# New tokens' inputs loaded during cache compression, and the sample step's window loads, exponential and products reordered

### What is the reference?

```python
# per sample: compressed scores pick blocks; selected, window and compressed outputs are added
o_c, p_c = cmp_branch(q, join_pad(past_kc, kc), join_pad(past_vc, vc), pos_s, cmp_pe, w_cmp, k_norm, rel_bias)
idx = select_blocks(p_c, pos_s)                       # 8 blocks of 64: first, last two, best five
o_s = sel_branch(q, join_pad(past_ks, ks), join_pad(past_vs, vs), pos_s, idx, rel_bias)
kw_all = jnp.concatenate([win[:, :, 0], kw], axis=1)  # 511 kept rows and the new one
vw_all = jnp.concatenate([win[:, :, 1], vw], axis=1)
o_w = win_attend(q, pos_s, kw_all, vw_all, k_pos, rel_bias)
o_att = gates[0] * o_c + gates[1] * o_s + gates[2] * o_w
```

### Which lines change?

In `compress`, GpSimd issues ten loads of the new tokens' inputs ahead of its second round of pages; after its last pages it clears the tiles and pads the queries. `prompt_keys` loses these loads, memsets and copies, does the new values' transposes and the importance product ahead of the prompt's transposes, and alternates DVE's copies with the picks. In `sample`, keys and values of the window have a semaphore each; the last 127 value rows come in loads of 112 and 15; the window's exponential stands behind all of ScalarE's direct loads; the compressed products come first on TensorE; and the window value products stand on both sides of the selected scores, six samples ahead and two behind.

```diff
@@ compress
+        def new_inputs(pool):
+            ld(t["q_new"][:], d["qT"][:, :, col].rearrange("r p n -> p r n"))
+            ld(t["near"][:], ...)
+            ld(t["pack"][:], d["rank_consts"])
+            ld(t["pages_int"][:], ...)
+            for k, v in enumerate(("vs", "vw")):
+                ld(t["v_new_T"][:, k], d["kvT"][KVROW[v], :, col])
+            for k in range(3):
+                ld(t["gr"][:, k:k + 1], ...)
+            ld(t["half_row"][:], d["half_row"])
...
                 pool.dma_start(t["band"][:], src).then_inc(s_band, 16)
+                new_inputs(pool)
                 with pool.Fori(0, NIT - 1) as i:
                     load_pages(pool, 2, i + 1)
...
+                pool.wait_ge(s_nl, 16 * N_NEW)
@@ prompt_keys, tensor
-                pe.wait_ge(s_qz, 2 * NB)
                 for b in range(NB):
                     mm = pe.matmul(psC[:], qz[:, b], ...)
                 mm.then_inc(s_mm, 1)
+                for k in range(2):
+                    mm = pe.transpose(psN[:, k], vn[:, k], t["ident"][:])
+                mm.then_inc(s_mm, 1)
+                pe.wait_ge(s_dv, dv_at["pair_sum"])
+                pe.matmul(psI[:], own4, junk[:], start=True, stop=True).then_inc(s_mm, 1)
                 pe.wait_ge(s_v, 32)
@@ prompt_keys, vector
-                for q in range(2, 8):
-                    copy_v(q)
...
+                for q in range(8):
+                    copy_v(q)
+                    if q < 5:
+                        step(f"pick{q}", ...)
+                    if q == 5:
...
@@ sample, scalar
                     if b == 0:
-                        for y in range(4):
-                            n = 127 if y == 3 else 128
-                            act.dma_start(wv[0:n, :, y], ...).then_inc(s_wl, 16)
-                    if b == 1:
-                        exp("win", 0)
+                        for y, a, n in ((0, 0, 128), (1, 0, 128), (2, 0, 128), (3, 0, 112), (3, 112, 15)):
+                            act.dma_start(wv[a:a + n, :, y], ...).then_inc(s_wv, 16)
+                exp("win", 0)
                 exp("sel", 1)
@@ sample, tensor
+                pe.wait_ge(s_z, 2)
+                pe.matmul(psA[:], t["ident"][:], none[:], start=True, stop=False)
...
                 pe.wait_ge(s_dv, dv_at["new_kw"])
...
+                pe.wait_ge(s_wv, 16 * 5)
+                for b in range(NB - 2):
+                    window_values(b)
+                pe.wait_ge(s_dv, dv_at["new_ks"])
                 for i, b in enumerate(LANDING):
...
+                for b in range(NB - 2, NB):
+                    window_values(b)
@@ sample, vector
-                dve.wait_ge(s_wl, 16 * 5)
+                dve.wait_ge(s_wl, 16)
                 step("new_kw", dve.tensor_copy(wk[:, :, 511], t["kwn"][:]))
```

More of the change, by code:

```diff
@@ L473, in compress @@
         PIECES = [(0, NCP)] + [(NCP + 256 * i, 256) for i in range(NIT)]
+        N_NEW = 10
+        s_nl = ctx.enter_context(nc.semaphore("cp_new_inputs_loaded"))
+        s_new = ctx.enter_context(nc.semaphore("cp_new_cleared"))
+        def new_inputs(pool):
+            col = slice(SEQ, NTOK)
+            ld = lambda a, b: pool.dma_start(a, b).then_inc(s_nl, 16)
+            ld(t["q_new"][:], d["qT"][:, :, col].rearrange("r p n -> p r n"))
+            ld(t["near"][:], bass.AP(tensor=d["line"].tensor, offset=512, ap=[[0, NB], [LINEW, NH], [1, 129]]))
+            ld(t["pack"][:], d["rank_consts"])
+            ld(t["pages_int"][:], bass.AP(tensor=d["page_table"].tensor, offset=0, ap=[[NPAGE, NB], [0, NH], [1, NPAGE]]))
+            for k, v in enumerate(("vs", "vw")):
+                ld(t["v_new_T"][:, k], d["kvT"][KVROW[v], :, col])
+            with nc.allow_non_contiguous_dma(reason="a few values per row"):
+                for k in range(3):
+                    ld(t["gr"][:, k:k + 1], bass.AP(tensor=d["gT"].tensor, offset=NH * k * NTOK + SEQ, ap=[[1, NB], [NTOK, NH], [1, 1]]))
+                ld(t["half_row"][:], d["half_row"])
         SHARES = ((0, 12, 6), (12, 12, 6), (24, 8, 8))
@@ L508, in _ @@
                 pool.dma_start(t["band"][:], src).then_inc(s_band, 16)
+                new_inputs(pool)
                 with pool.Fori(0, NIT - 1) as i:
                     load_pages(pool, 2, i + 1)
+                own = Own(pool)
+                own(pool.memset(t["bias_cmp"][:, 0:252], 0.0), s_new, 1)
+                own(pool.memset(t["bias_sel"][:, 0:64], NEG), s_new, 1)
+                own(pool.memset(t["bias_sel"][:, 64:128], 0.0), s_new, 1)
+                own(pool.memset(t["qz"][:], 0.0), s_new, 1)
+                pool.wait_ge(s_nl, 16 * N_NEW)
+                for g in range(2):
+                    r = slice(64 * g, 64 * g + 64)
+                    for b in range(NB):
+                        a = NH * b + 4 * g
+                        pool.tensor_copy(t["qz"][r, b, a:a + 4], t["q_new"][r, :, b])
+                pool.tensor_copy(t["bias_cmp"][:, 252:256], t["near"][:, 31:128:32])
+                pool.tensor_copy(t["bias_sel"][:, 0:1], t["near"][:, 128:129])
+                pool.tensor_copy(t["bias_sel"][:, 128:192], t["near"][:, 64:128])
             @block.sync
@@ L679, in prompt_keys @@
         psN = psJ[0:NB, 64:320].rearrange("p (k n) -> p k n", k=2)
-        vn = sb("v_new_T", [128, 2, NB])
-        qn, pack = sb("q_new", [128, 4, NB]), sb("rank_consts", [ROWS, PACKED])
+        pack, half_row, bias_c, pti, vn = t["pack"], t["half_row"], t["bias_cmp"], t["pages_int"], t["v_new_T"]
         iota, own4, lead, mine = (pack[:, a:a + n] for a, n in ((0, 128), (128, ROWS), (128 + ROWS, 128), (256 + ROWS, NB)))
-        half_row = sb("half_row", [128, 1])
-        bias_c, p = sb("bias_cmp", [ROWS, 256]), sb("rows_cmp", [ROWS, 256])
-        pti, pb2 = sb("pages_int", [ROWS, NPAGE], I32), sb("phys_block", [ROWS, NPAGE, 2])
+        p, pb2 = sb("rows_cmp", [ROWS, 256]), sb("phys_block", [ROWS, NPAGE, 2])
         imp, junk = sb("importance", [ROWS, 128]), sb("picked", [ROWS, 128])
@@ L692, in prompt_keys @@
             "v_loaded", "k_loaded", "v_transposed", "v_copied", "cleared", "gates_loaded", "gates_transposed", "tri_loaded"))
[L693 to L698, removed]
+        s_mm, s_dv, s_ac, s_l = (sem(n) for n in ("rank_products", "rank_steps", "rank_exp", "later_inputs_loaded"))
+        DV = ["s_cmp", "nm_cmp", "c_v_new", "rec_cmp", "p_cmp", "pair_sum", "pages_f", "even", "odd", "gated_cmp", "imp", "top", "index",
+              "float", "plus_one", "pick0", "pick1", "pick2", "pick3", "pick4", "ph1", "ph2", "phys_own", "c_pT_cmp", "rows"]
         dv_at = {n: i + 1 for i, n in enumerate(DV)}
-        PE = ["R_cmp", "imp", "v_new", "pT_cmp", "rows"]
+        PE = ["R_cmp", "v_new", "imp", "pT_cmp", "rows"]
         pe_at = {n: i + 1 for i, n in enumerate(PE)}
@@ L748, in _ @@
                     mm.then_inc(s_t, 1)
-                    if q == 1:
-                        pe.wait_ge(s_dv, dv_at["pair_sum"])
-                        pe.matmul(psI[:], own4, junk[:], start=True, stop=True).then_inc(s_mm, 1)
                 pe.wait_ge(s_g, 16)
@@ L755, in _ @@
                 mm.then_inc(s_gt, 1)
[L756 to L759, removed]
                 pe.wait_ge(s_dv, dv_at["gated_cmp"])
@@ L768, in _ @@
             def _(act):
[L769 to L782, removed]
+                ld = lambda a, b: act.dma_start(a, b).then_inc(s_l, 16)
+                ld(t["bias_win"][:], line(129, [1, 512]))
+                ld(t["ksn"][:], d["kvT"][KVROW["ks"], :, col])
+                ld(t["kwn"][:], d["kvT"][KVROW["kw"], :, col])
                 act.wait_ge(s_dv, dv_at["nm_cmp"])
@@ L807, in _ @@
                 dve.tensor_copy(t["cband"][:, :, 56:64], t["band"][:, :, 415:415 + 32 * 7 + 1:32])
-                dve.wait_ge(s_c, 16 * 6)
-                dve.wait_ge(s_bc, 1)
                 dve.wait_ge(s_mm, pe_at["R_cmp"])
@@ L812, in _ @@
                 step("nm_cmp", dve.tensor_reduce(mx[:], p[:], X, ALU.max, negate=True))
+                dve.wait_ge(s_mm, pe_at["v_new"])
+                step("c_v_new", dve.tensor_copy(t["v_new"][:], psN))
                 dve.wait_ge(s_ac, 1)
@@ L817, in _ @@
                 step("pair_sum", dve.scalar_tensor_tensor(junk[:], pv[:, :, 0], 1.0, pv[:, :, 1], ALU.mult, ALU.add))
-                copy_v(0)
-                copy_v(1)
                 step("pages_f", dve.tensor_copy(pb2[:, :, 1], pti[:]))
@@ L827, in _ @@
                 step("index", dve.max_index(idx[:], top[:], imp[:, 1:127]))
-                for q in range(2, 8):
-                    copy_v(q)
                 step("float", dve.tensor_copy(idf[:], idx[:]))
                 step("plus_one", dve.tensor_scalar(idf[:], idf[:], 1.0, None, ALU.add))
-                dve.wait_ge(s_mm, pe_at["v_new"])
-                step("c_v_new", dve.tensor_copy(t["v_new"][:], psN))
                 blocks = pb2[:].rearrange("p a b -> p (a b)")
[L835 to L842, removed]
+                for q in range(8):
+                    copy_v(q)
```

(44 more changed lines are left out.)

### What did one profiled run look like?

The page is one execution under the profiler, slowest core; times in us unless marked ns, Lnnn a source line. Parts: engine busy times, 40 slices in busy tenths (PEclk is TensorE's granted clock), DMA queues, the critical chain, the costliest instruction groups (busy, mean ns, idle before and its releaser), DMA issues. The chain is left out here.

```text
span 4123.7 us, 63576 instructions
## 1 busy us (share of the span) xinstructions
PE 3732.4 (91%) x23087; PEld 3138.0 (76%) x23087; DVE 1555.3 (38%) x3862; ACT 941.6 (23%) x2029; POOL 915.1 (22%) x1145
## 2 busy tenths in 40 slices
PE   7999998655789999995689999999999999999998
PEld 6888886654566777774478888888888888888887
DVE  4344342011666666542042225322253222532223
ACT  1010000000456666663021002210022101221102
POOL 1010101121344322223022123222132221322122
PEclk9999998777699999998699999999999999999999
DMA  4101002986465443314355555555555555555553
GB/s 173 42 16 55 11 29 86 303 249 212 115 173 136 119 116 96 93 45 121 120 169 151 152 152 172 170 151 153 161 168 165 152 153 169 161 144 153 151 151 107
DMA packets 346567, 558.03 MB, mean 135 GB/s; under 512 B 37582, under 2 KB 125006, under 8 KB 345111
## 3 DMA queue, kind: packets, MB, share of 16 engines
q1 hardware_dynamic: 300966, 492.95, 40.2%
q10 hardware_dynamic: 37417, 34.78, 2.8%
q0 software_dynamic: 7904, 26.48, 2.0%
HBM read 480.30 MB, written 78.50 MB: 136 GB/s over the span
## 5 line engine op out<-in xcount | busy, mean ns | idle before, releaser
L319 PE MATMUL ps_z<-x_gained,w_in_sb 128*128 128x257 f32 x2816 | 619.3, 380 | 20.7 <-DVE x_gained L355 20.7
L319 PEld LDWEIGHTS ps_z<-x_gained,w_in_sb 128*128 128x128 f32 x2816 | 532.1, 189 | 102.3 <-issue 21.8
L1120 ACT ACTIVATE PT_pr<-ps_p 128x384 f32<-128x384 f32 (+4 forms) x576 | 256.8, 496 | 247.5 <-PE ps_p L1067 221.2
L1784 PE MATMUL ps_tx<-ff,w_ring 128*128 128x257 f32 x1280 | 305.1, 380 | 7.8 <-DVE ff L1932 7.8
L1784 PE MATMUL ps_ty<-ff_sums,w_ring 128*128 128x257 f32 x1280 | 305.3, 380 | 0.0
L1784 PE MATMUL ps_ty<-h_sums,w_ring 128*128 128x257 f32 x1280 | 304.2, 379 | 0.2 <-issue 0.2
L1784 PE MATMUL ps_tx<-h_gained,w_ring 128*128 128x257 f32 x1280 | 303.3, 379 | 0.0
L1894 POOL TENSOR_TENSOR h<-h,u 128x257 f32<-128x257 f32 x192 | 135.0, 703 | 692.5 <-DVE u L2021 305.3
L1784 PEld LDWEIGHTS ps_tx<-ff,w_ring 128*128 128x128 f32 x1280 | 242.6, 190 | 44.4 <-issue 8.2
L1784 PEld LDWEIGHTS ps_ty<-ff_sums,w_ring 128*128 128x128 f32 x1280 | 243.1, 190 | 36.6
L1784 PEld LDWEIGHTS ps_ty<-h_sums,w_ring 128*128 128x128 f32 x1280 | 242.2, 189 | 36.7 <-issue 0.6
(11 more groups left out here) (293 smaller groups left out, 5466.9 us busy)
## 6 DMA issues: line engine op xcount, KB each, us to landing
w_ring<-scratch_w_sums SPq DMA_DIRECT2D x640, 256.0 KB, 2.6
w_ring<-in_w_tail SPq DMA_DIRECT2D x480, 256.0 KB, 2.6
w_blocks_pr<-in_w_tail SPq DMA_DIRECT2D x40, 1024.0 KB, 8.6
scratch_w_sums<-w_blocks_pr SPq DMA_DIRECT2D x40, 1024.0 KB, 5.3
pages<-in_cache_cmp SPq DMA_DIRECT2D x192, 128.0 KB
pages<-in_cache_cmp ACTq DMA_DIRECT2D x192, 128.0 KB
pages<-in_cache_cmp POOLq DMA_DIRECT2D x128, 128.0 KB, 4.1
w_in_sb<-in_w_in SPq DMA_DIRECT2D x22, 512.0 KB, 13.8
```

The lines of the kernel that those rows point to most:

```text
L319: mm = pe.matmul(o, wg[:, k] if name == "g" else win[:, m, k], aT[:, c % 2, k, h * HF:(h + 1) * HF], start=(k == 0), stop=(k == KT - 1))
L1120: act.activation(PT[0:rows, turn_no[x] % 3, g, 0:128 * w], tbank(k, g)[0:rows, 0:w], ACT.Copy).then_inc(s_cp, 1)
L1784: mm = pe.matmul(bank[:, 0:HF], w[:, k], b, start=(name in ("P1", "P6", "P5") and k == 0), stop=(name in ("P2", "P4", "P3") and k == 3), s ...
```

### How fast was the old version?

| | us |
|---|---|
| time, median of 3 | 4131.6 (4129.7 to 4132.03) |
| profiled execution, its own time | 4125.9 |
| its span | 4123.7 |
| PE / DVE / ACT / POOL busy, share of the span | 91% / 38% / 23% / 22% |
| mean granted TensorE clock | 0.952 |
| `compress`, by the timeline | 697 to 1012 |
| `prompt_keys` | 1013 to 1048 |
| `sample` | 1923 to 2040 |

### Faster or slower?

New time over old: 0.9899, so faster.

The changed kernel takes 4094.6 us (median of 4, 4083.3 to 4097.8) where the kernel before takes 4131.8 (median of 4, 4129.7 to 4140.1). The ratio is 0.9899, 95% interval 0.9883 to 0.9915. The profiled execution took 4083.3 us, the fastest of the four, so its stretches add up to more than the medians differ by.

What follows compares the result with a forecast made beforehand. The prediction saw a serial chain behind compression and a sample-step wait for window values that the scores do not need. It summed 11 - 1.5 + 31 = 40.5 us saved, giving 4091 us, range 4081 to 4103.

Steps and rivals of the forecast that it cites:

- DMA engines nearly idle (share 0.12): Sample step, last 11 us of DVE's 49.33 us wait: one transfer, the load of 127 rows, stuck on one or two engines.
- the sample step 31 us: Sample step: exponential 22 us earlier plus 9 to 10 us from fewer window value products ahead, 31 us saved.
- The exponential was taken to move 22 us earlier: Sample step: the exponential follows ScalarE's loads at 1965 rather than at 1987.34, 22 us earlier.
- ScalarE's 21 loads: Sample step: ScalarE issues its 21 remaining loads in about 22 us, as SyncE does, from 1943 to 1965.
- The products between exponential and selected scores: Sample step: TensorE does six of eight samples' window values, about 11 us instead of 20.69; 9 to 10 us saved.
- keys waited for alone: Sample step: with 112 + 15 rows and this separate wait, ScalarE's loads end at 1965 and the exponential follows.
- the stage behind compression 11 us: Between compression and the prompt's attention: first scores start near 1013 instead of 1023.7; 11 us counted.
- DVE's interleaved copies: Between compression and the prompt's attention: these copies and picks may save a little more; no size given.
- TensorE's low clock: Between compression and the prompt's attention: it may eat the little that DVE's copies and picks save; no size given.
- ten small loads in compression: GpSimd issues them just before its second page round, about 0.7 us each; 1.5 us of loss counted.
- push GpSimd's second round of pages back: Compression: ten loads delay this round 4 to 5 us, once; loads from two other queues fill most of that.

### Why was the prediction right, and where its parts were off?

The main cause of the gain is the load of the last 127 window value rows. As one load it held back the loads behind it on ScalarE's queue and all that waited for the values: these were complete 52.7 us after the sample step's start, and ScalarE's next load took 30.6 us to issue. In loads of 112 and 15 rows the values were there after 24.3 us and the stall was gone. This split alone, in the kernel before, shortened the sample step from 119.2 to 91.2 us and the kernel to 0.992 of its time (0.9903 to 0.9937). The whole change without the split left the step at 121.9 us. The second cause is the new tokens' inputs being loaded and padded under compression: with only this and the reordered steps of the stage behind compression, the kernel took 0.9963 of its time (0.9949 to 0.9978).

The rows of the kernel before on which this rests: the step's first load, the issue of the four value loads, the selected scores, and the next stage's first load; then all 28 direct loads of ScalarE, with their least, median and longest issue in ns.

```profile
1923.45 0.39 ACTq L1404 DMA_DIRECT2D win_k<-in_win_k  x1
...
1932.56 4.94 ACTq L1410 DMA_DIRECT2D win_v<-in_win_v  x4
...
2011.32 9.01 PE L1422 MATMUL ps_rows_sel<-sel_kv,qz_sb 128*64 128x512 f32 x16
...
2042.69 1.01 SPq L1637 DMA_DIRECT2D ff<-scratch_mixT  x2
```

```profile
L1364 ACTq DMA_DIRECT2D sel_kv<-in_sel_kv x28: 476/491/30566, 1928.0 to 2004.7; - x28
```

Point by point:

**The prediction said that DMA engines nearly idle (share 0.12) in the last 11 us of the wait meant one transfer stuck on one or two engines, the load of 127 rows, with ScalarE's queue stalled behind it.** Right. With 127 rows in one load the stall was there in both orders of the step, with 126 and 1 (one run) or 112 and 15 it was not. The Trainium skill, page "DMA: Bandwidth & Descriptors", section "Why a DMA increments its semaphore by 16 and not by 1", states that a DMA runs on the largest number of engines up to 16 that divides the size of the slowest dimension on both of its sides, and that 127 partitions go to one engine. The runs agree for 127 rows (38.6 us from the end of the issue), and for 126: on fourteen engines by that rule, and no stall in the trace. No row here shows how many engines each load used; the share of 0.12 includes other loads.

**It gave the sample step 31 us; it was 28.2.** The exponential was taken to move 22 us earlier and moved 19.5 (44.4 us after the step's start instead of 63.9). ScalarE's 21 loads were taken to begin 19.6 us after the step's start and began after 20.9, as the value loads are now five and take 7.67 us to issue instead of 4.94; and they took 23.5 us to issue where SyncE's took 22. The products between exponential and selected scores gave 10.7 us, against 9 to 10 predicted. From the start of the selected scores to the next stage the step got 2.0 us longer (33.3 against 31.4), for which the prediction had nothing. The scores took 10.0 us from 9.0, at a granted clock of 0.72 against 0.76 in the windows of the two traces. The transposes took 1.12 from 0.71, at a granted clock of 0.50 against 1.00. The other 0.5 us lie between the last store and the next stage's first load.

**It counted keys waited for alone, with the exponential behind the 21 loads, as part of the mechanism of that gain.** This credit was misplaced, though the sum did not suffer. The window scores and their maxima were ready 22 us after the step's start, and then waited another 22 us for ScalarE to finish issuing. Separate waits, the exponential's new place and the products' new order together gave nothing beyond the split: 91.1 us with them, 91.2 without. With the exponential put back ahead of the last fourteen direct loads, where it also stands in the kernel with the split alone, the other parts pay 15.5 us: the step took 75.7 us and the kernel 0.9849 of the time before (0.9831 to 0.9867), against 0.9899. In the rows of these two kernels the exponential comes 10.8 us sooner after the step's start (25.0 against 35.8), the products between it and the selected scores take 10.7 us less (13.3 against 24.0), and what follows takes 6.0 us more (37.4 against 31.4), of which 3.39 are a wait for the last direct loads. The new place of the exponential is a loss of 15 us inside a change that gains. Of the products' order, having two samples' behind the scores is worth 2.4 us by one pair of profiles.

**It gave the stage behind compression 11 us; it was 14.0.** The earlier start was right: TensorE began 10.9 us after the stage's first load before and 0.04 after. That alone is the 11 us. The prediction left open whether DVE's interleaved copies save more or TensorE's low clock eats it. Another 3.1 us went between the first scores and the next stage (25.3 to 22.2), where several steps changed their order; no run separates DVE's copies from the rest.

**It charged 1.5 us for ten small loads in compression; the profiled pair shows 1.2.** The size stays open. It had the ten issues push GpSimd's second round of pages back by 4 to 5 us. The round began 2.2 us later (765.24 against 763.00), of which 1.1 was already there at the load ahead of the ten: the ten took 6.0 us to issue, and GpSimd's idle time ahead of the round fell from 8.50 to 3.65 us. With only the value load split, and none of these ten loads, that round began at 768.85, so the rows show no push beyond the spread. Compression lasted 320.8 and 322.8 us in two profiles with its old program and 320.7 to 327.5 (mean 323.9) in six with its new one, so a loss of 1 to 3 us and none at all both fit.

**The time was predicted as 4091 us in 4081 to 4103, and 4094.6 was measured.** The sum was 40.5 us; by medians the gain was 37.2, and the profiled executions differ by 42.5. That the two large terms add up to what was measured is partly luck: 31 was 2.8 too much for the sample step and 11 was 3.0 too little for the stage behind compression, and the two misses have nothing to do with each other. The spread between executions of the changed kernel (14.5 us) is of the size that compression (6.7 us between profiles of one program), the prompt stage (867.8 to 874.9) and the tail (2081.0 to 2086.8) show in kernels that differ nowhere in those stages.

### What carries over to other kernels?

Where a wait ends with a DMA while the DMA engines' share is far under one, look at the row counts of the loads before looking at the order of work: here (share 0.12) two loads in place of one brought 28 us of the sample step, and the reordering around them, as built, nothing. An engine that both issues loads and computes does its arithmetic behind the issues ahead of it in its program: here the exponential began within 0.1 us of the end of the 21st issue, though its scores had been ready for 22 us. Once a stall is gone, ask again what stands last: here it was a 0.7 us exponential behind 21 issues.

### What did the runs show of the hardware?

One DMA of 127 rows (8 pieces of 512 bytes each, 508 KB) took about 38.6 us from the end of its issue, some 13 GB/s, while the three value loads of 512 KB in the changed kernel landed in 7.8 (median). The issue behind it on the same queue took 30.55 to 30.57 us in the three kernels that have this load (the kernel before, the same with the early inputs alone, and the changed kernel with the 127 rows in one load), against a median of 0.49. SyncE's queue was not held back: its 21 direct loads took 21.8 us to issue with the slow load in flight and 22.0 without. Of the 119 us of the sample step before, TensorE worked 54.6, at a mean granted clock of 0.57 of full speed, where 0.50 is the lower level of 1.2 GHz. The clock was at 0.50 at the step's start, reached 1.00 some 5 us into the window scores, and was back at 0.50 within 3 us of their end. It stayed at 0.50 through the 20.7 us of busy time in compressed and window value products that followed, and reached 1.00 again some 4 us into the selected scores (0.76 over their 9 us). A window value product took 361 ns (median) in both kernels, with about 4 us of waiting between the window scores and the products before and 25.5 us after. What the level is worth shows in the last two samples' sixteen products: 1.95 us in the changed kernel, at a granted clock of 1.00, and 3.58 us at 0.50 with the exponential put back ahead of the last fourteen direct loads.
